# A two-layer hybrid encoder step on eight cores: attention moved behind the other mixer groups, and another rule for spreading the mixer over the feed-forward

## The chip, the cores and the metric

The kernel runs on all eight cores of one Trainium2 chip. Every core does the same program on its own data: two of the sixteen prompt sequences and one of the eight short sample sequences. There is no traffic between the cores. The metric is the time of the slowest core in microseconds (us), as the median of several runs.

## The reference, cut to what matters

```python
D_MODEL, SEQ, DEPTH, DEC_SEQ, D_FF = 1024, 2048, 2, 32, 2816   # CHUNK = 64, WINDOW = 128

def trunk_layer(x, lp, pos0, past):
    h = rmsnorm(x, lp['g_mix'])
    z = h @ lp['w_in']                                    # 1024 -> 2048
    q, k, v, c_b, c_c, c_h, g_u, g_v, p_in = jnp.split(z, split_points(), axis=-1)
    # A: 4 query heads, 2 key heads, each chunk of 64 reads chunks c-2, c-1, c, with sinks
    o_attn = window_attention_prompt(q, k, v, lp['sink'])
    # B: short gated convolution
    o_conv = c_b * causal_dwconv3(c_c * c_h)
    # C: gating inside chunks of 128 positions
    o_gmlp = gelu(g_u) * (W_s @ layernorm(gelu(g_v)) + b)
    # D: trailing means over 2/4/8/16 positions minus the token, then a small linear
    o_pool = multiscale_pool(p_in) * scale
    x = x + jnp.concatenate([o_attn, o_conv, o_gmlp, o_pool], axis=-1) @ lp['w_out']
    up = causal_dwconv3(rmsnorm(x, lp['g_ffn']) @ lp['w_up'])   # 1024 -> 5632
    gate, val = jnp.split(up, 2, axis=-1)
    x = x + (silu(gate) * val) @ lp['w_down']                   # 2816 -> 1024
    return x
```

Two such layers are followed by a last rmsnorm. Besides y, the newest keys, values and convolution rows are outputs.

## The kernel before

A core cuts its two prompts into eight units of 512 positions; the sample sequence of 32 positions goes along with unit 7. Activations stand transposed (features on partitions, positions along the row), so that a projection is a chain of matmuls of 128x128 weights on 512 columns. Units are taken in pairs, and the chain of stages is unit 0 layer 0, unit 1 layer 0, unit 0 layer 1, unit 1 layer 1, unit 2 layer 0 and so on: 16 entries. The program emits for each step i the mixer of entry i (`stage_M`), the feed-forward of entry i-1 (`stage_F`) and the norm ahead of the next feed-forward (`stage_N`), and the three are meant to run side by side. The first mixer runs alone (below: the opening), and the last feed-forward too.

A **feed-forward** has two parts. The up-projection makes 22 blocks j, each of 16 matmuls (`psb<-hnF,wsF`), and each block then passes ScalarE (three scaled copies, one silu), VectorE (three multiply-adds on `cc`) and GpSimd (one add into `cc`, one product into `act`). The down-projection makes 8 output tiles of 22 matmuls each (`psb<-act,wsF`), in two halves of 11, and each tile ends in one VectorE add into `xT`. All 22 `act` tiles must be there before the second half of the first tile.

A **mixer** has its norm (`sq`, `rst`, `hnM`), rotary q and k, the two gMLP projections and the gating (`bsrS`, `vlnb`: two GpSimd steps for each of four blocks, then a small matmul group), attention in four query blocks (`kT,qab` scores, VectorE maximum L873, ScalarE exp into `Pf`, VectorE normalisation into `Pn` L889, transposes `ident_bf,Pn`, ScalarE copy `PT`, matmul `PT,vtm`), the convolution group, the pooling group, and last the output projection (`psb<-mixT,wsM`, 64 matmuls). In the code before, the groups are written in the order gMLP, attention, convolution, pooling.

What sets the order of the instructions on each engine is a planner, `Sched`. Each operation carries the span of its stage in virtual time: a feed-forward has (i-1, i), the mixer beside it (i-1, i-1+VM). `_virtual` puts the operations of one span at even distances by their planned durations, in the order in which they are written. `_schedule` then builds the engines' queues: of the ready operations it takes the one that can start first, and among equals the one of the smallest virtual time. A mixer operation also may not go ahead of the TensorE operation of the feed-forward that stands 0.15 (`LEAD`) before it in virtual time. Engines and queues are strictly in order, so a late operation holds up all that stands behind it on its engine.

Weights are converted once: the first use of a tile is a GpSimd-queue load from float32, stored back as bf16 by the SyncE queue (`im_u`, `im_d`, `im_m`), and later uses load that copy from the SyncE queue. The feed-forward has 4 weight buffers, the mixer 3, and there are 8 PSUM banks.

Of the kernel before, what the change touches and what calls it, by code (L numbers as in the profile page):

```python
# [8 lines left out]
AF = mybir.ActivationFunctionType  # L9
# [21 lines left out]
VM = 0.85  # L31
# [11 lines left out]
class Sched:  # L43
# [7 lines left out]
    LEAD = 0.15  # L51
    NB = 8
# [50 lines left out]
    def _virtual(self):  # L103
# [317 lines left out]
def build_program():  # L421
# [47 lines left out]
    with es:  # L469
# [66 lines left out]
        def emit(S, assign):  # L536
# [41 lines left out]
            def VC(out, in_, reads, writes, n, psum=False):  # L578
                V(lambda e: e.tensor_copy(out=out, in_=in_), reads, writes, n, "tt", psum)  # L579
# [126 lines left out]
            def stage_M(un, l):  # L706
# [130 lines left out]

                for sg in segs:
# [96 lines left out]
                assert len(segs) == 1  # L935
                sg = segs[0]
                n, c0 = sg["n"], sg["c0"]
                first = (not sg["s"]) and sg["t0"] == 0
                pk2 = [("pp", 0), ("pp", 1)]
                nk2 = [("pp", 0), ("pp", 1)]  # L940
                if sg["s"]:
                    for hf in range(2):
                        S.dma("sp", lambda e, hf=hf: e.dma_start(out=pp[:, hf, 13:15], in_=st_conv[l][:, hf * 128:(hf + 1) * 128].rearrange("t p -> p t"),
                                                                allow_slow_non_contiguous=True), f"d_sconv{hf}", writes=[("pp", hf)])
                elif first:
                    V(lambda e: e.memset(pp[:, :, 13:15], 0.0), [], pk2, 4)
                else:
                    VC(pp[:, :, 13:15], phalo[l][:], [("phalo", l)], pk2, 4)
                for hf in range(2):
                    bh, bhk = proj(un, wch, wchk, hf * 128, tw)  # L950
                    A(SC[3][:, 0:tw], bh[:, 0:tw], AF.Copy, [bhk], ["S3"], tw)
                    bc_, bck = proj(un, wcc, wcck, hf * 128, tw)
                    TT(pp[:, hf, 15:15 + tw], bc_[:, 0:tw], SC[3][:, 0:tw], ALU.mult, [bck, "S3"], [("pp", hf)], tw, psum=True)
                    cwb = C_CONV + hf * 3
                    V(lambda e, hf=hf, cwb=cwb: e.tensor_scalar(out=SC[4][:, 0:tw], in0=pp[:, hf, 15:15 + tw], scalar1=col(l, cwb, 2), scalar2=None, op0=ALU.mult),
                      [("pp", hf), "colt"], ["S4"], tw // 2, "ts")
                    for tap in (1, 0):
                        STT(SC[4][:, 0:tw], pp[:, hf, 13 + tap:13 + tap + tw], col(l, cwb, tap), SC[4][:, 0:tw], ALU.mult, ALU.add,
                            [("pp", hf), "colt", "S4"], ["S4"], tw)
                    bb, bbk = proj(un, wcb, wcbk, hf * 128, tw)  # L960
                    TT(mixT[:, 2 + hf, 0:tw], bb[:, 0:tw], SC[4][:, 0:tw], ALU.mult, [bbk, "S4"], [("mix" + sf, 2 + hf)], tw, psum=True)
                if sg["last"]:
                    VC(cstg[:].rearrange("p t h -> p h t"), pp[:, :, 13 + tw:15 + tw], pk2, ["cstg"], 4)
                    dst = o_sconv[0][l] if sg["s"] else o_pconv[sg["b"]][l]
                    state_out_T(cstg[:].rearrange("p t h -> p (t h)"), 4, ["cstg"], dst)
                else:
                    VC(phalo[l][:], pp[:, :, 13 + tw:15 + tw], pk2, [("phalo", l)], 4)

                wp, wpk = yield ("m", l * NMT + 7)
                if sg["s"]:  # L970
                    for hf in range(2):
                        S.dma("sp", lambda e, hf=hf: e.dma_start(out=pp[:, hf, 0:15], in_=st_pool[l][:, hf * 128:(hf + 1) * 128].rearrange("t p -> p t"),
                                                                allow_slow_non_contiguous=True), f"d_spool{hf}", writes=[("pp", hf)])
                elif first:
                    V(lambda e: e.memset(pp[:, :, 0:15], 0.0), [], nk2, 30)
                else:
                    VC(pp[:, :, 0:15], pinh[l][:], [("pinh", l)], nk2, 30)
# [290 lines left out]
```

How the kernel before makes its waits and increments, by code:

```python
            def body(e):  # L1206
                for it in S.prog[eng_name]:
                    if it[0] == "wait":
                        e.wait_ge(sems[it[1]], it[2])
                    else:
                        ins = it[1](e)
                        ins.then_inc(sems[it[2]], it[3])
```

## Time and profile before

| | |
|---|---|
| median of 3 runs | 3463.34 us (3458.59 to 3466.28) |
| the profiled execution | 3453.72 us, span of the slowest core 3452.2 us |
| spans of the eight cores | 3439.2 to 3452.2 us |
| TensorE busy | 2982.0 us (86%) |
| VectorE, ScalarE, GpSimd busy | 2088.2, 1815.0, 1284.5 us |
| mean granted TensorE clock | 0.949 to 0.956 by core |

The profile is a page for the slowest core and a trace that can be asked further. Steps below are named by the feed-forward in them, counted from 0 to 15; their edges are the first up-projection matmul, the first down-projection matmul, and the first up-projection matmul of the next step. "Busy" adds the durations of an engine's instructions in a stretch.

### The profile page before, as it was taken

How to read it: one execution, taken by the hardware profiler on the slowest of the kernel's cores; microseconds unless marked ns; L12 is line 12 of the kernel's file. 1: busy time of each engine (PE TensorE's matmuls, PEld its weight loads, DVE VectorE, ACT ScalarE, POOL GpSimd, SP SyncE). 2: the span in 40 equal slices, each digit the busy share in tenths (PEclk: the TensorE clock that was granted, in tenths of full speed). 3: DMA queues.
4: the chain of work that ended last, by engine and by line, in shares of the span. 5: the costliest groups of instructions: out<-in, count | busy, mean ns of one | idle time of the engine just before them, and what ended most of it. 6: DMA issues, size and time to landing. Idle time of an engine off the chain costs nothing.

```text
span 3452.2 us, 57144 instructions; the slowest of 8 cores (3439.2 to 3452.2 us)
## 1 busy us (share of the span) xinstructions
PE 2982.0 (86%) x15812; PEld 1376.6 (40%) x15812; DVE 2088.2 (60%) x4470; ACT 1815.0 (53%) x3561; POOL 1284.5 (37%) x1481
## 2 busy tenths in 40 slices
PE   2688789787898898989899898999899898888997
PEld 1233334333344343434444343444444344443443
DVE  1485374752757657474765757485866747647573
ACT  1364273642736646473655647373745737537372
POOL 0244153441433415243442515242442425514362
PEclk9799999898999999999999999999999898998998
DMA  8567756677345343434445343435444242342443
GB/s 170 126 153 172 188 138 171 154 193 189 117 140 173 93 151 110 143 100 147 156 126 178 111 146 115 137 114 155 154 130 151 95 131 93 104 119 77 117 153 101
DMA packets 188534, 473.75 MB, mean 137 GB/s; under 512 B 49314, under 2 KB 52160, under 8 KB 188096
## 3 DMA queue, kind: packets, MB, share of 16 engines
q1 hardware_dynamic: 173504, 422.51, 38.7%
q0 software_dynamic: 14720, 47.59, 8.7%
q8 instruction: 136, 2.23, 0.3%
q14 instruction: 174, 1.43, 0.2%
HBM read 452.48 MB, written 65.12 MB: 150 GB/s over the span
## 4 chain that ended last, share of the span: by engine, by line
PE 55%; DVE 17%; issue 9%; ACT 9%; DMA 4%; POOL 4%; SPq 1%; DVEq 0%; ACTq 0%; POOLq 0%
PE psb L585 54%; DVE cc L573 4%; ACT L562 2%; ACT cc L562 2%; POOL scr L576 2%; DVE scr L570 2%; DVE hnM L573 1%; DVE scr L573 1%; DMA wsF<-wd 1%; DMA y_p<-scr 1%; DVE Pn L889 1%; SPq L687 1%; POOL cc L576 1%; ACT ct L562 1%; DMA im_d<-wsF 1%
## 5 line engine op out<-in xcount | busy, mean ns | idle before, releaser
L585 PE MATMUL psb<-hnF,wsF 128*128 128x512 bf16 x5632 | 1359.8, 393 | 74.8 <-DVE fhalo L579 20.1
L573 DVE SCALAR_TENSOR_TENSOR cc<-psb,coltS,cc 128x510 f32<-128x510 f32 (+3 forms) x1188 | 807.0, 689 | 294.4 <-ACT ct L562 123.6
L585 PEld LDWEIGHTS psb<-hnF,wsF 128*128 128x128 bf16 x5632 | 545.8, 100 | 754.6 <-issue 195.0
L585 PE MATMUL psb<-act,wsF 128*128 128x512 bf16 x2816 | 637.5, 386 | 43.0 <-DMA wsF<-wd 15.4
L562 ACT ACTIVATE cc<-psb,coltS 128x512 f32<-128x512 f32 (+1 forms) x792 | 497.1, 640 | 324.5 <-PE psb L585 315.2
L576 POOL TENSOR_TENSOR cc<-cc,ct 128x511 f32<-128x511 f32 (+1 forms) x396 | 464.1, 1172 | 373.7 <-DVE fhalo L579 211.5
L576 POOL TENSOR_TENSOR act<-cc 128x512 bf16<-128x512 f32 x352 | 457.0, 1304 | 276.0 <-ACT cc L562 224.7
L570 DVE TENSOR_TENSOR xT<-psb,xT 128x512 f32<-128x512 f32 (+1 forms) x288 | 179.1, 633 | 573.0 <-PE psb L585 571.7
L585 PE MATMUL psb<-hnM,wsM 128*128 128x512 bf16 x1664 | 411.1, 394 | 57.6 <-DVE scr L751 14.3
L576 POOL TENSOR_TENSOR cc<-cc,hcon 128x4 f32<-128x4 f32 x264 | 58.3, 221 | 1054.5 <-DVE fhalo L579 873.5
L585 PEld LDWEIGHTS psb<-act,wsF 128*128 128x128 bf16 x2816 | 274.9, 99 | 382.6 <-issue 71.6
L562 ACT ACTIVATE sq<-xT 128x512 bf16<-128x512 f32 (+1 forms) x288 | 163.2, 582 | 473.7 <-DVE xT L570 255.8
L562 ACT ACT_TABLE_LOAD x242 | 310.5, 1283 | 31.0 <-PE psb L585 17.2
L562 ACT ACTIVATE cc<-cc 128x512 f32<-128x512 f32 (+1 forms) x396 | 225.7, 582 | 113.9 <-POOL cc L576 87.3
L585 PEld LDWEIGHTS psb<-hnM,wsM 128*128 128x128 bf16 x1664 | 160.7, 100 | 271.6 <-issue 109.9
L562 ACT ACTIVATE ct<-psb,coltS 128x511 f32<-128x511 f32 (+1 forms) x396 | 252.7, 638 | 25.7 <-POOL cc L576 25.4
L585 PE MATMUL psb<-mixT,wsM 128*128 128x512 bf16 x1024 | 243.7, 387 | 11.5 <-ACT mixT L562 4.8
L562 ACT ACTIVATE sq<-psb 128x512 bf16<-128x512 f32 (+1 forms) x66 | 38.9, 594 | 276.7 <-PE psb L1117 276.2
L585 PEld LDWEIGHTS psb<-mixT,wsM 128*128 128x128 bf16 x1024 | 99.4, 99 | 132.8 <-issue 26.5
L889 DVE TENSOR_SCALAR Pn<-Pf,ast 128x192 bf16<-128x192 f32 (+3 forms) x260 | 116.5, 448 | 26.9 <-DVE ast L886 0.3
L562 ACT ACTIVATE Pf<-psb,ast 128x192 f32<-128x192 f32 (+3 forms) x260 | 107.2, 412 | 37.3 <-DVE Pn L889 20.2
L585 PE MATMUL psb<-sq,ones_bf 128*128 128x512 bf16 (+1 forms) x288 | 95.6, 366 | 23.4 <-ACT sq L562 18.9
(149 smaller groups left out, 2561.8 us busy)
## 6 DMA issues: line engine op xcount, KB each, us to landing
wsF<-im_u SPq DMA_DIRECT2D x308, 512.0 KB, 3.7
wsM<-im_m SPq DMA_DIRECT2D x168, 512.0 KB, 4.0
wsF<-im_d SPq DMA_DIRECT2D x224, 352.0 KB, 3.0
wsF<-wu POOLq DMA_DIRECT2D x44, 512.0 KB, 9.4
im_u<-wsF SPq DMA_DIRECT2D x44, 512.0 KB, 8.0
io<-x_p SPq DMA_DIRECT2D x64, 256.0 KB, 5.4
y_p<-scr SPq DMA_DIRECT2D x64, 256.0 KB, 3.5
wsM<-wm POOLq DMA_DIRECT2D x24, 512.0 KB, 8.2
```

The lines of the kernel that those rows point to most:

```text
L562: S.op("act", lambda e: e.activation(out=out, in_=in_, func=func, **kw), reads=reads, writes=writes, dur=d, tset=tset)
L570: V(lambda e: e.tensor_tensor(out=out, in0=in0, in1=in1, op=op), reads, writes, n, "tt", psum)
L573: V(lambda e: e.scalar_tensor_tensor(out=out, in0=in0, scalar=scalar, in1=in1, op0=op0, op1=op1), reads, writes, n, "stt", psum)
L576: S.op("pool", lambda e: e.tensor_tensor(out=out, in0=in0, in1=in1, op=op), reads=reads, writes=writes, dur=0.2 + n * 0.0021, part=part)
L585: ins = e.matmul(o, lhsT=l_, rhs=r_, start=st, stop=sp_)
L687: S.dma("sp", lambda e, st=st, src=src, r0=sg["t0"] + tb * 128, nt=nt, half=half: e.dma_start(out=st[0:nt, 0:512], in_=src[r0:r0 + nt, hal ...
L889: e.tensor_scalar(out=pn[0:nqx, eo, hh, w[0]:w[1]], in0=pf[0:nqx, eo, 0:nk], scalar1=st_[0:nqx, eo, 3:4], scalar2=None, op0=ALU.mult),
```

## The change

The mixer's code for the convolution and pooling groups moves from behind attention to ahead of it; nothing in that code is altered, and the operations of the program stay the same. The moved block is 81 lines, of which the first stand here. The planner's spacing changes too. In a span that holds a feed-forward, only TensorE operations now count for the distances. A paced mixer is spread by its own durations as before, but its first quarter (FA = 0.25) is stretched over 0.66 (UPS) of its span and its other three quarters stand in the rest. VM goes from 0.85 to 0.88.

```diff
-VM = 0.85
+VM = 0.88
...
+    FA = 0.25
+    UPS = 0.66
...
-            tot = sum(o["dur"] for o in g) + 1e-9
+            lead = any(o["prio"] == 1 for o in g)
+            wt = [o["dur"] if o["eng"] == "pe" or not lead else 0.0 for o in g]
+            tot = sum(wt) + 1e-9
             acc = 0.0
-            for o in g:
-                o["vt"] = v0 + (v1 - v0) * acc / tot
-                acc += o["dur"]
+            for o, w in zip(g, wt):
+                f = acc / tot
+                if o["paced"]:
+                    f = f / self.FA * self.UPS if f < self.FA else self.UPS + (f - self.FA) / (1.0 - self.FA) * (1.0 - self.UPS)
+                o["vt"] = v0 + (v1 - v0) * f
+                acc += w
...
                     TT(mixT[:, 4:6, col0:col0 + nt], i0_, ubuf[:, :, col0:col0 + nt], ALU.mult,
                        [bk, ("u" + sf, 0), ("u" + sf, 1)], [("mix" + sf, 4), ("mix" + sf, 5)], 2 * nt, psum=True)
+
+                wcb, wcbk = yield ("m", l * NMT + 4)
+                wcc, wcck = yield ("m", l * NMT + 5)
+                wch, wchk = yield ("m", l * NMT + 6)
...
                 for sg in segs:
                     n, c0 = sg["n"], sg["c0"]
...
-                wcb, wcbk = yield ("m", l * NMT + 4)
-                wcc, wcck = yield ("m", l * NMT + 5)
-                wch, wchk = yield ("m", l * NMT + 6)
...
                 MIX = [("mix" + sf, c) for c in range(8)]
```

**TensorE, middle of the up-projection of step 5.** `hnF,wsF` are up-projection matmuls, `hnM,wsM` and `wsM,hnM` mixer projections, `kT,qab`, `ident_bf,Pn` and `PT,vtm` the three attention groups. In the kernel before, after up-projection matmul 208 of 352:

```order
L585 MATMUL psb<-kT,qab 128x192 x4
L585 MATMUL psb<-hnF,wsF 128x512 x8
L585 MATMUL psb<-ident_bf,Pn 128x128 x8
L585 MATMUL psb<-hnF,wsF 128x512 x8
L585 MATMUL psb<-PT,vtm 64x256 x4
L585 MATMUL psb<-hnM,wsM 128x512 x8
```

In the changed kernel, after matmul 144 and as far as 264 (line numbers are 7 higher there):

```order
L592 MATMUL psb<-hnM,wsM 128x512 x9
L592 MATMUL psb<-hnF,wsF 128x512 x8
L592 MATMUL psb<-hnM,wsM 128x512 x8
L592 MATMUL psb<-hnF,wsF 128x512 x72
L592 MATMUL psb<-hnM,wsM 128x512 x8
L592 MATMUL psb<-hnF,wsF 128x512 x24
L592 MATMUL psb<-hnM,wsM 128x512 x8
L592 MATMUL psb<-hnF,wsF 128x512 x16
```

Attention has left the up-projection, and longer runs of up-projection blocks stand alone.

**TensorE, down-projection of step 5.** `act,wsF` are its matmuls, `mixT,wsM` the output projection, `bsrS` and `wmTS,vlnb` the gMLP gating. Before, attention, gating, convolution and pooling are done by then, and it ends:

```order
L585 MATMUL psb<-act,wsF 128x512 x11
L585 MATMUL psb<-mixT,wsM 128x512 x24
L585 MATMUL psb<-sq,ones_bf 128x512 x2
...
L585 MATMUL psb<-act,wsF 128x512 x11
L585 MATMUL psb<-sq,ones_bf 128x512
L585 MATMUL psb<-act,wsF 128x512 x143
```

Changed, at the edge between the two projections, in attention, and at the end:

```order
L592 MATMUL psb<-hnF,wsF 128x512 x8
L592 MATMUL psb<-hnM,wsM 128x512 x16
L592 MATMUL psb<-bsrS 128x256
...
L592 MATMUL psb<-ident_bf,Pn 128x128 x8
L592 MATMUL psb<-kT,qab 128x192 x2
L592 MATMUL psb<-act,wsF 128x512 x11
...
L592 MATMUL psb<-act,wsF 128x512 x11
L592 MATMUL psb<-mixT,wsM 128x512 x24
...
L592 MATMUL psb<-act,wsF 128x512 x11
L592 MATMUL psb<-sq,ones_bf 128x512
L592 MATMUL psb<-act,wsF 128x512 x22
```

The output projection stands behind 143 of the 176 down-projection matmuls instead of behind 22, and 33 instead of 154 follow it.

**VectorE, end of step 5.** `xT<-psb,xT` are the adds after output and down-projection tiles, `hnF` the norm that the next up-projection reads. Before:

```order
L570 TENSOR_TENSOR xT<-psb,xT 128x512
L570 TENSOR_TENSOR hcon<-fhalo,coltS 128x44
L570 TENSOR_TENSOR hcon<-hcon,htmp 128x44
L570 TENSOR_TENSOR hcon<-fhalo,coltS 128x44
L570 TENSOR_TENSOR xT<-psb,xT 128x512 x9
L573 SCALAR_TENSOR_TENSOR hnF<-xT,coltS,rst 128x512 x8
L570 TENSOR_TENSOR xT<-psb,xT 128x512 x6
```

Changed:

```order
L577 TENSOR_TENSOR xT<-psb,xT 128x512
L586 CAST mixT<-psb 128x2x128
L586 COPY vtm<-vtm 128x128
L577 TENSOR_TENSOR xT<-psb,xT 128x512 x9
L580 SCALAR_TENSOR_TENSOR hnF<-xT,coltS,rst 128x512 x8
L577 TENSOR_TENSOR xT<-psb,xT 128x512
```

One down-projection tile, not six, is left behind the norm.

## Rows read from the trace of the kernel before

**Rows 1.** The page: TensorE's busy time, then its granted clock in 40 slices.

```profile
PE 2982.0 (86%) x15812; PEld 1376.6 (40%) x15812; DVE 2088.2 (60%) x4470; ACT 1815.0 (53%) x3561; POOL 1284.5 (37%) x1481
...
PEclk9799999898999999999999999999999898998998
```

**Rows 2.** Busy time by stretch: up- and down-projection of steps 0, 2, 5; up-projection of 15.

```profile
core 0: us, PE busy (x) PEld busy (x) DVE busy (x) ACT busy (x) POOL busy (x), PEclk, DMA share, GB/s
...
178.70:337.40 158.70, 135.65 (x666) 60.35 (x665) 112.35 (x229) 93.87 (x177) 80.44 (x79) 0.94 0.72 165
337.40:405.20 67.80, 49.55 (x204) 19.95 (x203) 15.75 (x24) 8.85 (x14) 11.09 (x18) 0.92 0.90 203
...
597.10:771.00 173.90, 143.91 (x686) 63.16 (x685) 106.62 (x223) 99.37 (x182) 80.48 (x80) 0.90 0.71 173
771.00:840.30 69.30, 49.52 (x202) 21.29 (x201) 14.88 (x25) 6.07 (x10) 9.46 (x15) 0.83 0.82 189
...
1250.30:1382.40 132.10, 120.19 (x615) 54.30 (x614) 98.97 (x212) 91.52 (x170) 64.93 (x72) 0.96 0.38 122
1382.40:1441.30 58.90, 56.30 (x252) 24.70 (x251) 22.39 (x34) 13.28 (x21) 10.87 (x11) 0.97 0.45 138
...
3286.50:3380.60 94.10, 90.26 (x725) 45.49 (x724) 73.34 (x223) 74.73 (x192) 68.44 (x122) 0.98 0.44 141
```

**Rows 3.** The same view, first to last attention matmul: steps 1, 5, 11; all fifteen.

```profile
453.70:502.20 48.50, 38.88 (x200) 15.90 (x200) 36.86 (x93) 38.84 (x86) 22.04 (x26) 0.89 0.42 133
...
1297.60:1348.90 51.30, 41.50 (x214) 16.81 (x214) 38.76 (x92) 40.35 (x89) 24.07 (x29) 0.90 0.25 81
...
2473.20:2521.40 48.20, 43.47 (x238) 19.17 (x238) 40.34 (x98) 42.04 (x90) 23.29 (x27) 0.93 0.32 109
...
sum 822.60, PE 667.84 PEld 282.34 DVE 612.17 ACT 648.18 POOL 370.21; mean PE 44.52 PEld 18.82 DVE 40.81 ACT 43.21 POOL 24.68
```

**Rows 4.** TensorE's timeline in step 5: start, duration, what, idle before.

```profile
1308.26 3.48 PE L585 MATMUL psb<-hnF,wsF 128*128 128x512 bf16 x8 [0.31 <-ACT Pf L562]
...
1315.55 1.01 PE L585 MATMUL psb<-ident_bf,Pn 128*128 128x128 bf16 x8 [2.93 <-DVE mixT L570]
...
1352.25 1.89 PE L585 MATMUL psb<-hnF,wsF 128*128 128x512 bf16 x8
...
1410.26 31.03 PE L585 MATMUL psb<-act,wsF 128*128 128x512 bf16 x143
```

**Rows 5.** Groups by shape in step 5's up-projection: busy us, mean ns.

```profile
L889 DVE TENSOR_SCALAR Pn<-Pf,ast 128x192 bf16<-128x192 f32 x16 | 8.9, 554 | 1.7
L955 DVE TENSOR_SCALAR scr<-pp,coltS 128x512 f32<-128x512 f32 x2 | 2.1, 1044 | 0.1
L813 DVE TENSOR_SCALAR gv<-gv,mv,lnr 128x256 f32<-128x256 f32 x4 | 2.3, 641 | 0.0
L562 ACT ACT_TABLE_LOAD x13 | 16.7, 1283 | 0.2
L576 POOL TENSOR_TENSOR gv<-gv,bcS 128x256 f32<-128x256 f32 x4 | 3.0, 749 | 0.5 <-DVE gv L813 0.5
L576 POOL TENSOR_TENSOR vlnb<-gv,bcS 128x256 bf16<-128x256 f32 x4 | 2.9, 729 | 0.5 <-DVE Pn L889 0.2
```

**Rows 6.** Timelines of ScalarE and VectorE, the norm's end in step 5.

```profile
1415.74 0.69 ACT L562 ACTIVATE rst<-psb,coltS 128x512 f32<-128x512 f32 x1
1416.52 0.63 ACT L562 ACTIVATE rst<-rst 128x512 f32<-128x512 f32 x1
...
1417.25 5.39 DVE L573 SCALAR_TENSOR_TENSOR hnF<-xT,coltS,rst 128x512 bf16<-128x512 f32 x8 [3.66 <-ACT rst L562]
```

**Rows 7.** The opening: busy time over its attention; `Pn` by shape, 115 to 128 us.

```profile
91.20:127.90 36.70, 28.25 (x190) 14.52 (x190) 23.78 (x74) 20.12 (x64) 8.07 (x12) 0.81 0.55 127
...
L889 DVE TENSOR_SCALAR Pn<-Pf,ast 128x192 bf16<-128x192 f32 x6 | 1.9, 320 | 0.6
```

More of the change, by code:

```diff
@@ new lines, in stage_M @@
+                if sg["s"]:
+                    for hf in range(2):
+                        S.dma("sp", lambda e, hf=hf: e.dma_start(out=pp[:, hf, 13:15], in_=st_conv[l][:, hf * 128:(hf + 1) * 128].rearrange("t p -> p t"),
+                                                                allow_slow_non_contiguous=True), f"d_sconv{hf}", writes=[("pp", hf)])
+                elif first:
+                    V(lambda e: e.memset(pp[:, :, 13:15], 0.0), [], pk2, 4)
+                else:
+                    VC(pp[:, :, 13:15], phalo[l][:], [("phalo", l)], pk2, 4)
@@ new lines, in stage_M @@
+                for hf in range(2):
+                    bh, bhk = proj(un, wch, wchk, hf * 128, tw)
+                    A(SC[3][:, 0:tw], bh[:, 0:tw], AF.Copy, [bhk], ["S3"], tw)
+                    bc_, bck = proj(un, wcc, wcck, hf * 128, tw)
+                    TT(pp[:, hf, 15:15 + tw], bc_[:, 0:tw], SC[3][:, 0:tw], ALU.mult, [bck, "S3"], [("pp", hf)], tw, psum=True)
+                    cwb = C_CONV + hf * 3
+                    V(lambda e, hf=hf, cwb=cwb: e.tensor_scalar(out=SC[4][:, 0:tw], in0=pp[:, hf, 15:15 + tw], scalar1=col(l, cwb, 2), scalar2=None, op0=ALU.mult),
+                      [("pp", hf), "colt"], ["S4"], tw // 2, "ts")
+                    for tap in (1, 0):
+                        STT(SC[4][:, 0:tw], pp[:, hf, 13 + tap:13 + tap + tw], col(l, cwb, tap), SC[4][:, 0:tw], ALU.mult, ALU.add,
+                            [("pp", hf), "colt", "S4"], ["S4"], tw)
+                    bb, bbk = proj(un, wcb, wcbk, hf * 128, tw)
+                    TT(mixT[:, 2 + hf, 0:tw], bb[:, 0:tw], SC[4][:, 0:tw], ALU.mult, [bbk, "S4"], [("mix" + sf, 2 + hf)], tw, psum=True)
@@ new lines, in stage_M @@
+                if sg["last"]:
+                    VC(cstg[:].rearrange("p t h -> p h t"), pp[:, :, 13 + tw:15 + tw], pk2, ["cstg"], 4)
+                    dst = o_sconv[0][l] if sg["s"] else o_pconv[sg["b"]][l]
+                    state_out_T(cstg[:].rearrange("p t h -> p (t h)"), 4, ["cstg"], dst)
+                else:
+                    VC(phalo[l][:], pp[:, :, 13 + tw:15 + tw], pk2, [("phalo", l)], 4)
+                wp, wpk = yield ("m", l * NMT + 7)
+                if sg["s"]:
+                    for hf in range(2):
+                        S.dma("sp", lambda e, hf=hf: e.dma_start(out=pp[:, hf, 0:15], in_=st_pool[l][:, hf * 128:(hf + 1) * 128].rearrange("t p -> p t"),
+                                                                allow_slow_non_contiguous=True), f"d_spool{hf}", writes=[("pp", hf)])
+                elif first:
+                    V(lambda e: e.memset(pp[:, :, 0:15], 0.0), [], nk2, 30)
+                else:
+                    VC(pp[:, :, 0:15], pinh[l][:], [("pinh", l)], nk2, 30)
@@ L838, in stage_M @@
+                if sg["last"]:
+                    VC(pstg[:].rearrange("p t h -> p h t"), pp[:, :, tw:tw + 15], nk2, ["pstg"], 30)
+                    dst = o_spool[0][l] if sg["s"] else o_ppool[sg["b"]][l]
+                    state_out_T(pstg[:].rearrange("p t h -> p (t h)"), 30, ["pstg"], dst)
+                else:
+                    VC(pinh[l][:], pp[:, :, tw:tw + 15], nk2, [("pinh", l)], 30)
                 for sg in segs:
@@ L941, in stage_M @@
[L941 to L977, printed above, removed]
```

74 lines of the change are left out of this document (34 added, 40 removed).

## The prediction

> **What bounds the kernel now.** I read the page first. TensorE is busy 2982.0 of 3452.2 us, none of the others over 60%, and the granted clock is at or near full in nearly all slices [rows 1]. So TensorE's work, in order, sets the time, and a change in the order of the work can only gain in two places: where TensorE waits (470 us in all), and where it runs at the lower of its two clock levels.
>
> Then I cut the run into its steps [rows 2]. Step 5 stands for the ten ordinary ones (1 and 3 to 11): up-projection 132.1 us with TensorE busy 120.2, VectorE 99.0, ScalarE 91.5; down-projection 58.9 us with TensorE busy 56.3, VectorE 22.4, ScalarE 13.3. Thus 11.9 us of waits stand in the first part and 2.6 in the second, and the helpers' work is piled on the first. The last step shows an up-projection with no mixer beside it: 94.1 us, TensorE busy 90.3, clock 0.98. The feed-forward alone hardly makes TensorE wait.
>
> The next view puts the loss at one place. From the first to the last attention matmul, the 15 windows hold 822.6 us with TensorE busy 667.8, so 154.8 us of waits; in step 5 it is 51.3 less 41.5 [rows 3]. Over the ten ordinary windows (first and last of them in the rows) the waits sum to 84.9 us, 8.5 a step. The clock there is 0.89 to 0.93. What that costs in busy time is one less the clock, times busy: 4.2 us in step 5, 43 us over the ten, 4.3 a step. The timeline shows both: 2.93 us of waiting for VectorE, and an up-projection group of 8 matmuls in 3.48 us where the usual is 1.89 [rows 4], so 1.2 GHz in place of 2.4 after a series of short waits. The opposite case is the end of the down-projection: 143 matmuls in 31.03 us, 217 ns each, full clock, nothing else to do [rows 4]. Attention shares VectorE and ScalarE with the convolution of the up-projection, while both stand nearly idle beside the down-projection.
>
> **What the change moves.** Counted in the two orders, as matmuls of 512 columns, an ordinary step had some 163 of 236 mixer matmuls ahead of the down-projection, and has 96 to 116 now. Attention stands between down-projection matmuls 22 to 44 and 132 to 143. TensorE's own work is unchanged, so all terms are waits and clock.
>
> (a) *Removed*, a step: 8.5 us of waits and 4.3 of clock in attention's window, and 2.1 us of waits between it and the down-projection (my sum of the timeline's idle times over the ten steps). Together 14.9.
>
> (b) *The up-projection left behind.* It has fewer fillers; per block of 16 matmuls (3.5 us at 217 ns) the helpers need less than that, as step 15 shows: 3.8 us of waits and 0.98 of clock in 22 blocks plus the sample's. I keep the 4.4 us that ordinary steps lose before attention. Cost nothing; the cover is the in-order slack of three helpers, and without it I would lose what (a) gains.
>
> (c) *The edge between the projections*, a new place for the gMLP gating. In the changed order 16 mixer matmuls (3.5 us) stand between the last up-projection block and the first gating group. That group needs the last block's two early VectorE steps, then in VectorE's queue the convolution's product, L955 at 1.04 us, another multiply-add and one L813 at 0.64, then GpSimd 0.75 and 0.73 [rows 5]. I get about 7.8 us from the end of the block against 3.5 of cover: 4.3 of waiting, about 1 more at the second group. The third multiply-add of the last block is queued behind all four L813 and the convolution, so `act` 21 comes at about 16.6 us, where TensorE asks for it at 15.4. From below this could be 2.5 us (if gv is ready early, as before, where the gating's waits are already in the 8.5), from above 7. I take 5.5.
>
> (d) *Attention beside the down-projection.* Its 29 us of VectorE work (8 maxima, 16 `Pn`, the small steps, 7 adds) stands beside about 38 us of TensorE work: 121 down matmuls at 217 ns, 16 more projections, 8 us of attention. Between scores and transposes of a block I count 9 to 11 us of other TensorE work against 7 to 8.5 us of chain; the cover holds, by little in the second block. The opening bounds it from above: attention with hardly a feed-forward beside it, 36.7 us with TensorE busy 28.3, so 8.5 us of waits and clock 0.81 [rows 7]. From below: 0. I take 2.5, nearer to none because 26 us of down matmuls fill what was empty there.
>
> The `Pn` step takes 554 ns beside the up-projection and 320 ns in the opening, where GpSimd is nearly idle [rows 5, 7]; I left the saving of 16 x 0.23 = 3.7 us of VectorE out of the sum. The Trainium skill (SBUF — State Buffer, Who interferes with whom) says that VectorE in its two-port modes and GpSimd lock each other out for whole instructions. By that rule the saving is real wherever GpSimd rests, and (d) would be 1 rather than 2.5, some 20 us less in all; the two rows agree with it.
>
> (e) *The end of the step.* The next up-projection needs `hnF`. From the last `sq` matmul: 0.69 and 0.63 us on ScalarE, then 5.39 us for eight chunks [rows 6], first chunk after 2.4 us, last after 7.1. Now 22 down matmuls (4.8 us) cover this, 11 in a few steps, where 143 did. The next block eats a chunk in 0.43 us, so it wants the last at 7.8: just covered, or 1.7 us late with 11. The last down add and with it half of the final transposes in layer-1 steps stand behind the norm, 1 to 2 us. I take 1.
>
> What would hurt here is a table load in that chain: 1283 ns on the trace, 13 in step 5's up-projection [rows 5]; I take it as done during the `sq` matmul. The Trainium skill (ScalarE: Activation LUTs, What ACT_TABLE_LOAD costs) gives a change of set about 1.38 us of drain besides, 2.66 in all. No gap of that length shows in this trace; by the page, (e) would be some 1.4 higher and the sum 21 us worse.
>
> (f) *Clock* around the new waits: 0.5 to 4.5 (at the opening's 0.81 over some 30 us of busy time, more); I take 1.
>
> Ordinary step: 14.9 out, 5.5 + 2.5 + 1 + 1 = 10 in, so -5. Ten of them: -50 us. Steps 12 to 14 carry the sample too; there attention's windows lose 14.6 us of waits and 7.5 of clock each, and with 15 put back I take -7: -21. Steps 0 and 2 convert weights and are short of DMA: shares of 0.72 and 0.90 in step 0, at 165 and 203 GB/s [rows 2], so 40 MB in 226 us; at 203 GB/s they need 197, and step 2's 43 MB need 213 of 243. TensorE waits 18 and 20 us in their down-projections. With mixer work there the loads get time, while the up-projection asks for them faster. Bounds: 0 and -30 each; I take -12 each: -24. The opening and last step stay; the opening's order differs by a few rows: ±5, 0.
>
> Sum: -95 us. The profiled execution (3453.7) becomes 3359; the median lies 10 us above it, so 3463 - 95 = 3368.
>
> **Rivals.**
> - *Full gain.* GpSimd's silence speeds VectorE and gating is early: (c) 4, (d) 1, (e) 0.5, (f) 1, so -8.4 x 10 - 10 x 3 - 26 - 30 = -170: 3293. For it: the `Pn` rows and the covers above. Against it: the edge, where three engines' queues meet.
> - *The waits only change places.* (c) 7, (d) 4.5, (e) 1.5, (f) 2, nothing from DMA: 3463. The order might also hardly do what the words say, since the planner picks by earliest start; but attention did move in all ordinary steps, so this needs the waits themselves.
> - *Slower, by a late serial chain.* Attention, output projection, norm and the next block are now one chain with 33 matmuls behind it. If attention waits as in the opening (8.5) and the clock falls with it (4.5), then 5.5 + 8.5 + 1 + 4.5 = 19.5 comes in for 14.9: +4.6 x 13 = +60, less 24: 3499. It decides once the new losses pass 17 us a step. For it: the opening's row. Against it: there the fillers were absent.
>
> **How the numbers follow.** Forecast 0.60 (own range 3320 to 3430), full gain 0.20, places only 0.07, slower 0.13. A measurement of this kernel can tell about 0.2%, 7 us. Faster 0.80, same 0.07, slower 0.13. The range takes in the forecast and the full gain, 3290 to 3455, and leaves out 2 in 10.
>
> **What would show it.** Right: ordinary steps 5 us shorter on the mean; step 5 with an up-projection near 110 us and at most 5 us of waits, and a down-projection near 76 where 132.1 and 58.9 stand now; attention's window at a clock over 0.93 with under 4 us of waits; table loads down from 242 to about 171, counted in ScalarE's order. (c) shows as waits of TensorE for `vlnb` just after the last up-projection block, (e) as waits for `hnF`. Wrong: waits on `Pn` and `PT` over 8 us a step, a clock at 0.85 there, or down-projections in which TensorE waits for `wsF` or `wsM`.

## The result, and the profile after

The changed kernel takes 3255.2 us (median; 3254.3 the fastest) against 3463.3 for the kernel before in the same session: a ratio of 0.9405 with a 95% interval of 0.9381 to 0.9429, or 206 us less by the ratio. The prediction said 3368, so the direction was right and the gain was more than twice the forecast, outside the range and even beyond the rival of the full gain (3293). Some executions on this chip grant the cores of one die a lower clock throughout; the medians and ratios here and below leave them out.

The page of the changed kernel, slowest core, which answers to [rows 1]: busy time, granted clock in 40 slices, and the table loads.

```profile
span 3252.7 us, 57639 instructions; the slowest of 8 cores (3241.6 to 3252.7 us)
...
PE 2894.4 (89%) x15812; PEld 1361.4 (42%) x15812; DVE 2056.8 (63%) x4470; ACT 1735.1 (53%) x3490; POOL 1312.5 (40%) x1481
...
PEclk9898899898999999999999999999999999999998
...
L569 ACT ACT_TABLE_LOAD x171 | 219.4, 1283 | 40.2 <-DVE ast L967 12.2
```

The work is the same 15812 matmuls. The span fell by 199.5 us: TensorE waits 358 us instead of 470 (112 less), and its busy time is 88 us less. Cut by steps as below, 65 of these 88 are clock: busy time by one less the granted clock sums to 141 us before and 76 after. The other 23 are busy time that this cut does not assign. The same stretches as [rows 2], for steps 0, 2 and 5 (stretch; its length; busy time of PE, PEld, DVE, ACT, POOL; clock; DMA share; GB/s):

```profile
171.30:317.90 146.60, 119.18 (x555) 53.04 (x556) 94.88 (x185) 79.72 (x136) 71.41 (x70) 0.91 0.76 167
317.90:410.90 93.00, 70.69 (x320) 29.82 (x318) 33.94 (x70) 26.45 (x58) 20.21 (x27) 0.89 0.76 175
591.50:744.70 153.20, 120.62 (x560) 52.34 (x559) 87.26 (x184) 82.57 (x141) 69.61 (x70) 0.88 0.76 183
744.70:828.30 83.60, 68.24 (x329) 31.55 (x328) 34.78 (x65) 23.14 (x52) 19.91 (x25) 0.92 0.73 171
1202.60:1309.30 106.70, 102.54 (x514) 47.31 (x514) 85.28 (x162) 75.93 (x119) 65.49 (x70) 1.00 0.43 140
1309.30:1380.50 71.20, 68.01 (x349) 29.69 (x349) 37.96 (x88) 27.05 (x69) 13.35 (x13) 0.98 0.42 130
```

Step 5 went from 191.0 to 177.9 us, its up-projection from 132.1 to 106.7 with 4.2 us of waits where there were 11.9, its down-projection from 58.9 to 71.2 with 3.2. Cut in this way over the whole run ("wait" is the length less TensorE's busy time, "clock" is busy time by one less the granted clock; us per step, means):

| steps | before: length, wait, clock | after: length, wait, clock | difference | forecast |
|---|---|---|---|---|
| ordinary, 1 and 3 to 11 | 195.8, 17.0, 5.4 | 182.5, 9.2, 1.3 | -13.3 x 10 = -133 | -50 |
| with the sample, 12 to 14 | 226.9, 29.1, 11.8 | 204.2, 17.0, 2.5 | -22.7 x 3 = -68 | -21 |
| 0 and 2 together | 469.3, 91.0, 34.8 | 476.3, 97.7, 38.5 | +7 | -24 |
| opening and step 15 | 344.4 | 338.6 | -6 | 0 |

The attention windows, as in [rows 3], step 5, then all fifteen:

```profile
1320.90:1355.50 34.60, 31.41 (x183) 13.93 (x183) 21.37 (x60) 17.41 (x54) 8.71 (x8) 1.00 0.38 111
...
sum 514.40, PE 437.98 PEld 196.22 DVE 345.91 ACT 273.82 POOL 149.70; mean PE 29.20 PEld 13.08 DVE 23.06 ACT 18.25 POOL 9.98
```

They hold 514.4 us with 76.4 of waits, where 822.6 held 154.8; in the ten ordinary ones the waits went from 8.5 to 3.2 a step.

TensorE at the edge between the projections and in attention, step 5 (start, duration, what, idle before and its releaser), which answers to [rows 4]:

```profile
1301.46 1.89 PE L592 MATMUL psb<-hnF,wsF 128*128 128x512 bf16 x8
1303.19 3.62 PE L592 MATMUL psb<-hnM,wsM 128*128 128x512 bf16 x16
1307.77 0.26 PE L592 MATMUL psb<-bsrS 2*128 2x256 bf16 x1 [0.96 <-DVE mixT L577]
...
1308.69 0.26 PE L592 MATMUL psb<-bsrS 2*128 2x256 bf16 x1 [0.42 <-DVE fhalo L586]
...
1309.32 4.09 PE L592 MATMUL psb<-act,wsF 128*128 128x512 bf16 x11
...
1337.02 0.38 PE L592 MATMUL psb<-ident_bf,Pn 128*128 128x128 bf16 x4 [1.38 <-DVE Pn L977]
1339.10 0.38 PE L592 MATMUL psb<-ident_bf,Pn 128*128 128x128 bf16 x4 [1.70 <-DVE ast L577]
```

The edge costs 1.38 us of waits and, behind them, a granted clock of 0.60 (4.09 us for 11 matmuls that take 2.54 elsewhere); the two waits in attention cost 3.08.

### The profile page after: what moved, and what is told of

Same layout as the page of the kernel before. It is cut to its first block, busy times and chain, and to the rows that moved or that the text cites. A ratio compares the mean times of both kernels' runs of the same rounds, so it can differ in the third digit from the quotient of the medians.

```text
span 3252.7 us, 57639 instructions; the slowest of 8 cores (3241.6 to 3252.7 us)
## 1 busy us (share of the span) xinstructions
PE 2894.4 (89%) x15812; PEld 1361.4 (42%) x15812; DVE 2056.8 (63%) x4470; ACT 1735.1 (53%) x3490; POOL 1312.5 (40%) x1481
## 4 chain that ended last, share of the span: by engine, by line
PE 59%; DVE 16%; issue 11%; ACT 6%; DMA 3%; POOL 2%; SPq 2%; DVEq 1%; ACTq 0%; POOLq 0%
PE psb L592 58%; DVE cc L580 5%; ACT cc L569 2%; ACT L569 1%; DVE Pn L977 1%; DVE scr L580 1%; DVE hnM L580 1%; SPq L694 1%; POOL cc L583 1%; DVE scr L577 1%; ACT ct L569 1%; DMA wsF<-wd 1%; PE psb L701 1%; DVE gv L820 1%; DMA wsF<-wu 1%
## 5 line engine op out<-in xcount | busy, mean ns | idle before, releaser
L592 PE MATMUL psb<-hnF,wsF 128*128 128x512 bf16 x5632 | 1307.0, 384 | 76.2 <-DVE fhalo L586 26.7
L592 PE MATMUL psb<-act,wsF 128*128 128x512 bf16 x2816 | 668.9, 390 | 18.0 <-DMA wsF<-wd 9.2
L583 POOL TENSOR_TENSOR cc<-cc,ct 128x511 f32<-128x511 f32 (+1 forms) x396 | 472.7, 1194 | 360.6 <-DVE fhalo L586 266.9
L592 PE MATMUL psb<-hnM,wsM 128*128 128x512 bf16 x1664 | 400.2, 385 | 34.9 <-DVE hnM L580 16.0
L583 POOL TENSOR_TENSOR cc<-cc,hcon 128x4 f32<-128x4 f32 x264 | 65.0, 246 | 818.6 <-DVE fhalo L586 777.5
L977 DVE TENSOR_SCALAR Pn<-Pf,ast 128x192 bf16<-128x192 f32 (+3 forms) x260 | 114.2, 439 | 29.1 <-DVE Pn L977 2.3
L583 POOL TENSOR_TENSOR scr<-pp 64x526 f32<-64x526 f32 (+3 forms) x54 | 52.7, 976 | 189.7 <-ACT pp L569 184.8
L580 DVE SCALAR_TENSOR_TENSOR hnM<-xT,coltS,rst 128x512 bf16<-128x512 f32 x128 | 115.7, 959 | 20.5 <-ACT rst L569 20.4
```

Source lines behind the costliest of these rows:

```text
L580: V(lambda e: e.scalar_tensor_tensor(out=out, in0=in0, scalar=scalar, in1=in1, op0=op0, op1=op1), reads, writes, n, "stt", psum)
L583: S.op("pool", lambda e: e.tensor_tensor(out=out, in0=in0, in1=in1, op=op), reads=reads, writes=writes, dur=0.2 + n * 0.0021, part=part)
L592: ins = e.matmul(o, lhsT=l_, rhs=r_, start=st, stop=sp_)
L977: e.tensor_scalar(out=pn[0:nqx, eo, hh, w[0]:w[1]], in0=pf[0:nqx, eo, 0:nk], scalar1=st_[0:nqx, eo, 3:4], scalar2=None, op0=ALU.mult),
```

## The experiments

What had to be told apart was whether the gain is one of spacing (a lighter up-projection, whatever has left it), of attention's place alone, or of the table loads, 71 fewer. Twelve kernels ran. Their times are medians, their ratios are to the kernel before on the same chip, and differences in us between kernels of different sessions are taken from the ratios.

**Each half of the change alone.** e1 is the changed kernel with the convolution and pooling groups put back behind attention, so that attention comes earlier in the mixer:

```diff
-                wcb, wcbk = yield ("m", l * NMT + 4)
...   (the moved block)
                 for sg in segs:
                     n, c0 = sg["n"], sg["c0"]
...
+                wcb, wcbk = yield ("m", l * NMT + 4)
...
                 MIX = [("mix" + sf, c) for c in range(8)]
```

> The changed kernel with the moved block put back: attention written ahead of the convolution and pooling groups, the new spacing kept. In an ordinary step attention then starts just ahead of the down-projection and ends at down matmul 44 to 55, and the output projection comes at 165 instead of 143. Theory 1 (the loss before was attention sharing VectorE and ScalarE with the feed-forward's convolution; whatever takes it beside the down-projection wins): most of the gain stays, 3275 to 3310, and what is lost is lost at the end of the step, where only 11 down matmuls cover the norm, seen as waits for hnF of 2 to 3 us a step. Theory 2 (the order of the groups itself matters, the long chains must come last): 3350 or more. Theory 3 (table loads carry the gain; planned changes of set are 172 here, 171 in the changed kernel): as the changed kernel, 3260.

Measured 3355.3 us, ratio 0.9708 (0.9689 to 0.9727): not the 3275 to 3310 of theory 1, but the "3350 or more" of theory 2. e2 is the other half, the kernel before with only that block moved ahead of attention (the same diff the other way round, on the kernel before).

> The kernel before with the block moved and nothing else: old spacing, VM 0.85. Attention stands in the second half of the up-projection (matmul 224 to 352) in place of 136 to 240. Theory 1: nothing to gain, since attention still shares the helpers with the convolution: 3440 to 3480. Theory 2: a third of the gain or more, 3400 or less. Theory 3 (256 planned changes of set, 242 before): 14 x 1.28 us more on ScalarE, 3465 to 3485.

Measured 3440.5, ratio 0.9950 (0.9932 to 0.9968). Spacing alone gives 101 us and the move alone 17, against 206 for both: they work together. In e1 attention begins 16 matmuls before the end of the up-projection and stands across the edge. Step 5 of e1, TensorE:

```profile
1314.63 0.34 PE L592 MATMUL psb<-kT,qab 64*128 64x192 bf16 x4
1314.90 2.55 PE L592 MATMUL psb<-act,wsF 128*128 128x512 bf16 x11
...
1319.41 0.57 PE L592 MATMUL psb<-kT,qab 64*128 64x192 bf16 x4 [1.69 <-DVE fhalo L586]
1321.53 0.26 PE L592 MATMUL psb<-bsrS 2*128 2x256 bf16 x1 [1.55 <-POOL vlnb L583]
...
1325.01 0.37 PE L592 MATMUL psb<-bsrS 2*128 2x256 bf16 x1 [2.98 <-ACT Pf L569]
...
1328.23 0.37 PE L592 MATMUL psb<-bsrS 2*128 2x256 bf16 x1 [1.33 <-DVE ast L886]
```

Here the waits are what I had feared for the changed kernel: 9.1 us in this window, with the last block's steps, the gating and attention's chain in the same three queues. The up-projection of e1 is even shorter (101.7 us in the mean), and the down-projection gives it back (10.4 us of waits, 5.1 of clock).

**Even spacing.** e3 keeps the moved block and lets the mixer spread evenly:

```diff
-    UPS = 0.66
+    UPS = 0.25
```

> The changed kernel with UPS equal to FA (0.25): the feed-forward spaced by TensorE's time, attention last, but the mixer spread evenly over its 0.88. Attention runs from up matmul 290 to 304 to down matmul 77 to 88, so about a third of it is still beside the convolution, and 145 to 150 of 236 mixer matmuls are ahead of the down-projection (96 to 116 in the changed kernel, 163 before). Theory 1: between the two kernels, 3310 to 3360, the attention window with 4 to 6 us of waits a step. If the mixer's other work beside the up-projection costs nothing, nearer to 3290. Theory 3 (229 changes of set): 3430.

Measured 3345.2, ratio 0.9686 (0.9664 to 0.9707). Attention begins after up-projection matmul 288 of 352 in step 5 and again stands across the edge: 6.8 us of waits a step there, ordinary steps of 188.6.

**Old spacing in steps 0 and 2.** My forecast for the two converting steps had the wrong sign, so e4 is the changed kernel with the old spacing and the old 0.85 in these two only:

```diff
-            wt = [o["dur"] if o["eng"] == "pe" or not lead else 0.0 for o in g]
+            wt = [o["dur"] if o["eng"] == "pe" or not lead or o["conv"] else 0.0 for o in g]
...
-                if o["paced"]:
+                if o["paced"] and not o["conv"]:
...
+                S.conv = i in (1, 3)
...
-                    S.span = (i - 1.0, i - 1.0 + VM)
+                    S.span = (i - 1.0, i - 1.0 + (0.85 if S.conv else VM))
```

> The changed kernel, but steps 0 and 2, which convert the weights, use the old spacing (even by all engines' durations, 0.85). Step 0 took 226.3 us before and 239.6 in the changed kernel, step 2 243.0 and 236.7, where I had forecast 12 us less for each. If the new spacing starves the conversion (mixer loads and stores among the down-projection's, up-projection blocks waiting for the GpSimd-queue loads), both go back to about their old time, step 0 13 us shorter, step 2 6 longer: 3245 to 3258. If step 0's loss came from elsewhere (the opening's different end), no gain: 3262 to 3270.

Measured 3241.6, ratio 0.9378 (0.9362 to 0.9395), the fastest complete kernel of the study and a little below the expected range. It lies 9 us below the changed one by the two ratios and 14 by the two times, but the intervals overlap, so the steps say more than the times. Step 0 takes 227.3 instead of 239.6 us, step 2 239.3 instead of 236.7, and ordinary steps stay at 182.5. So the new spacing costs 12 us in step 0 and gives back 3 in step 2.

**Table loads.** In e5 (on the kernel before) and e6 (on the changed one) silu and gelu are replaced by a copy, in the same order of instructions, which leaves those two functions out of the computation:

```diff
-                    A(c_[:, 0, 0:tw], c_[:, 0, 0:tw], AF.Silu, [CK[0]], [CK[0]], tw, tset="silu")
+                    A(c_[:, 0, 0:tw], c_[:, 0, 0:tw], AF.Copy, [CK[0]], [CK[0]], tw, tset="silu")
...   (the same for the two gelus)
```

> The kernel before, same order of instructions, but the silu of the feed-forward and both gelus of the gating are plain copies, so that only the ln/exp table is ever needed and nearly all 242 table loads (310 us of ScalarE) fall away. Theory 3 (table loads between silu and exp are what the attention window loses its time on): a large gain, 150 us or more, attention windows with under 4 us of waits a step. Theory 1 (VectorE and ScalarE work of two kinds in one stretch, tables only a part of it): 30 to 90 us. If VectorE alone is the bound there: under 20.

> The same in the changed kernel (171 loads, 219 us of ScalarE). Theory 3: its gain is what is left of the 200 us of the change, so little, under 20, and the two kernels then stand within 60 us of each other. Theory 1: 10 to 40, and the two kernels still stand 130 us or more apart.

One table load is left in each. e5's profiled execution takes 3416.2 us, 41 below the 3457.1 of before beside it (no interval; one execution). e6 takes 3226.8, ratio 0.9339 (0.9323 to 0.9355), 23 below the changed kernel. Without nearly all loads the two kernels still lie 188 us apart, so the 71 loads less explain some 18 of the 206 us. And e5's attention still waits 8.4 us a step, where the table-load theory wanted less than 4.

**Lighter VectorE.** e7 and e8 shorten the third multiply-add of each up-projection block from some 510 columns to 8, so the convolution's third tap is left out on most columns:

```diff
-STT(c_[:, 1, c0 + 2:c0 + n], pt[1][:, c0:c0 + n - 2], tapv[:, 1, j, 0:1], c_[:, 1, c0 + 2:c0 + n], ...
+STT(c_[:, 1, c0 + 2:c0 + 10], pt[1][:, c0:c0 + 8], tapv[:, 1, j, 0:1], c_[:, 1, c0 + 2:c0 + 10], ...
```

> The kernel before, same order, with the third VectorE multiply-add of every up-projection block on 8 columns in place of 510 (the convolution's oldest tap of the value half is left out for nearly all positions): about 0.55 us less for each of 352 blocks, 190 us of VectorE. Theory 1: VectorE is part of the overload in the attention window: 60 to 130 us faster, the clock in the windows up from 0.89 to 0.95. If ScalarE and its table loads are the bound there: under 30.

> The same in the changed kernel, whose up-projections have 5 us of waits left in an ordinary step and no attention. Theory 1: 10 to 40 us, less than half of what the kernel before gains. If the up-projection of the changed kernel is bound by VectorE after all: 80 or more.

e7: 3390.3, ratio 0.9810 (0.9796 to 0.9825), 66 us less than before. e8: 3196.5, ratio 0.9246 (0.9231 to 0.9262), 55 us less than the changed kernel. I had expected e8 to gain less than half of what e7 gains, and that was wrong. An ordinary step gains 4.5 us in e7 and 3.5 in e8, where the waits of the up-projection go from 4.9 to 1.8 us. So VectorE is still most of what the up-projection of the changed kernel waits for. e7 says one thing more: its attention windows wait 8.1 us a step, against 8.5 before. Neither the table loads (e5) nor the length of this VectorE step is what attention waits for beside the up-projection. That it waits there for its own chain in queues that it shares with the blocks is my reading; no run takes that chain apart.

**How much, and where.** The last four are e4 with one number changed each. e9 and e10 alter the share of the mixer that stands beside the up-projection. e11 and e12 alter the end of its span, and with it how closely the whole mixer is packed:

```diff
-    FA = 0.25
+    FA = 0.40          e9;  0.15 in e10
...
-VM = 0.88
+VM = 0.96              e11; 0.80 in e12
```

> The kernel of run e4 (changed spacing, old spacing in steps 0 and 2) with FA = 0.40 in place of 0.25: some 128 mixer matmuls stand ahead of the down-projection in an ordinary step (about 101 in the changed kernel, 148 with even spacing), while attention still stands wholly beside the down-projection. Theory 1 (what costs is every helper step of the mixer that stands beside the up-projection, attention's or not: between e3 and the changed kernel an ordinary step lost 6.1 us for 47 matmuls, 0.13 us each): 3.5 us a step more, 13 steps, so 3280 to 3295 against 3243. Theory 2 (what costs is attention beside the up-projection and nothing else): within 10 us of 3243.

> As e9 with FA = 0.15: some 75 mixer matmuls ahead of the down-projection, the output projection behind 143 to 165 of its 176 matmuls. Theory 1: the up-projection loses another 3 us a step, and the waits beside the down-projection grow by less: 3200 to 3235. Theory 2 (attention's place only): within 10 us of 3243. A third theory (the end of the step, the prediction's term (e), is at its limit with 22 to 33 matmuls behind the output projection): the 11 to 22 left no longer cover the norm, 2 to 4 us a step: 3260 to 3290.

> As e4 with VM = 0.96 in place of 0.88: the output projection stands behind all 176 matmuls of the down-projection, with nothing behind it but the next up-projection. It prices term (e). If the chain at the end is as I summed it (0.7 and 0.6 us on ScalarE, first chunk 1.7 to 2.4 us, last chunk at 7.1 us against a block that eats one in 0.43 us), the next up-projection starts 4 to 6 us late in each of 13 steps and runs its first block at the lower clock: 3243 + 60 to 100 = 3300 to 3345. Against it: the step also moves 35 mixer matmuls out of the up-projection, worth some 4 us a step by theory 1, so a price below 4 us for the end would show as no change or a gain.

> As e4 with VM = 0.80: attention begins at the first down-projection matmul, the output projection stands behind 88 to 99 of 176, so 77 to 88 matmuls follow it, and some 128 mixer matmuls stand ahead of the down-projection. If the end of the step already costs nothing in the changed kernel (its trace shows no wait there), the longer cover brings nothing and the time is that of e9, 3280 to 3295. If the end costs something that the trace hides (clock, queues), this comes out below e9 by over 10 us.

Measured: e9 3249.1 (its profiled execution, no interval); e10 3269.5, ratio 0.9444 (0.9404 to 0.9484); e11 3315.3, ratio 0.9555 (0.9513 to 0.9596); e12 3327.7, ratio 0.9605 (0.9577 to 0.9634). The cores of e10 to e12 differ by 38 to 57 us in one execution, with the clock (0.943 to 0.963 in e12): in the traces of four cores of e10 and of two each of e11 and e12 it stands at 0.81 for 125 to 440 us in all. The times of these three kernels contain that. The other cores span 3233 to 3250 us in e10, 3283 to 3298 in e11 and 3287 to 3306 in e12. So I compare ordinary steps, of core 1, 1 and 6, those with the highest clock. All kernels whose order differs stand in one table, sorted by where attention begins in step 5 (in other steps it can be one or two groups of 11 matmuls off); 352 matmuls are the whole up-projection and 176 the whole down-projection:

| kernel | attention begins after | down matmuls behind the output projection | waits in attention, us a step | ordinary step, us |
|---|---|---|---|---|
| before | up 136 | 154 | 8.5 | 195.8 |
| e2 | up 224 | 165 | 10.6 | 195.9 |
| e3 | up 288 | 66 | 6.8 | 188.6 |
| e1 | up 336 | 11 | 7.9 | 191.4 |
| e12 | down 0 | 88 | 6.6 | 186.0 |
| e9 | down 11 | 44 | 2.9 | 181.0 |
| after, e4 | down 33 | 33 | 3.2, 3.1 | 182.5, 182.5 |
| e10 | down 44 | 22 | 3.1 | 182.3 |
| e11 | down 77 | 0 | 2.9 | 186.7 |

What follows. (1) The waits in attention halve between e12 and e9. From e9 to e10 a quarter of the mixer moves from one projection to the other (140 against 78 mixer matmuls ahead of the down-projection in step 5) and the step changes by no more than 1.5 us. The theory that every mixer step beside the up-projection costs (3280 to 3295 for e9, 3200 to 3235 for e10) has fallen; attention's place counts for more. (2) e12 missed both its expectations: it should have equalled e9, and is 5 us a step worse with nearly the same mixer share (141 against 140 matmuls). (3) With nothing behind the output projection (e11) an ordinary step is over 4 us longer than in e4 and e10: behind the output projection TensorE waits 4.8 us a step in e11, 0.3 in e10 and 0.0 in the changed kernel. That is as my sum of the chain said for one step; the total of e11 lies in its range of 3300 to 3345 only by the cores of lower clock.

The first matmul of attention doesn't sort the steps by itself. In e12 five of the ten ordinary steps begin attention behind 11 down matmuls, as nine of e9's ten do, and three of the five still wait 7.0 to 7.9 us, where those of e9 wait 2.7 to 4.1. In these three only 22 down matmuls stand between the first scores and the first transposes; in the other two, which wait 3.5 and 3.6 us, 33 do, and in eight of e9's nine 33 to 55. Nor does that number sort them alone: four steps of e12 that begin at down 0 with 33 wait 6.7 to 8.2 us, and the ninth of e9, with 22, waits 2.9. TensorE of e12 in step 3, which is such a case:

```profile
935.24 2.55 PE L593 MATMUL psb<-act,wsF 128*128 128x512 bf16 x11
...
943.87 0.48 PE L593 MATMUL psb<-kT,qab 64*128 64x192 bf16 x2 [2.29 <-ACT Pf L570]
...
946.46 4.11 PE L593 MATMUL psb<-act,wsF 128*128 128x512 bf16 x11 [0.93 <-POOL act L584]
```

VM = 0.80 packs attention more closely besides moving it, so the distance from the edge and the down matmuls inside attention were not told apart.

e12 also shows what waits at the edge. TensorE, then ScalarE, then GpSimd, step 5:

```profile
1339.17 0.34 PE L593 MATMUL psb<-kT,qab 64*128 64x192 bf16 x2
...
1349.03 0.47 PE L593 MATMUL psb<-kT,qab 64*128 64x192 bf16 x2 [0.87 <-ACT Pf L570]
1354.41 0.58 PE L593 MATMUL psb<-pooled,wpbS 128*128 128x512 bf16 x1 [4.91 <-DVE Pn L978]
1354.79 4.52 PE L593 MATMUL psb<-act,wsF 128*128 128x512 bf16 x11
```

```profile
1343.87 0.63 ACT L570 ACTIVATE cc<-cc 128x512 f32<-128x512 f32 x1 [3.69 <-POOL cc L584]
1344.52 1.28 ACT L570 ACT_TABLE_LOAD   x1
1345.81 0.30 ACT L570 ACTIVATE ast<-ast,coltS 128x2 f32<-128x2 f32 x1
...
1346.59 0.41 ACT L570 ACTIVATE Pf<-psb,ast 128x192 f32<-128x192 f32 x1
```

```profile
1338.47 2.26 POOL L584 TENSOR_TENSOR scr<-pp 64x526 f32<-64x526 f32 x2 [0.94 <-ACT pp L570]
1340.87 1.06 POOL L584 TENSOR_TENSOR scr<-scr 64x524 f32<-64x524 f32 x1
1342.07 1.06 POOL L584 TENSOR_TENSOR scr<-pp 128x526 f32<-128x526 f32 x1
1343.09 0.69 POOL L584 TENSOR_TENSOR cc<-cc,hcon 128x4 f32<-128x4 f32 x1
```

The first scores end at 1339.5, the first exp starts at 1346.6. It stands in ScalarE's queue behind the silu of the last up-projection block (1343.87), which had waited 3.69 us for GpSimd, where four pooling steps stood ahead of that block's `cc<-cc,hcon`; then comes a table load. In step 5 of e9 the same silu waits 3.74 us for GpSimd in the same way, and attention loses less than half of what it loses here: there the delay has cover. I read this from the traces; a kernel with only the pooling steps displaced was not tried.

The end of the step without cover, e11 in step 5 (its slowest core):

```profile
1405.63 0.38 PE L593 MATMUL psb<-sq,ones_bf 128*128 128x512 bf16 x1 [1.08 <-DVE xT L578]
1406.35 0.38 PE L593 MATMUL psb<-sq,ones_bf 128*128 128x512 bf16 x1 [0.34 <-ACT sq L570]
1408.90 1.01 PE L593 MATMUL psb<-sq,ones_bf 128*128 128x512 bf16 x2 [2.17 <-ACT sq L570]
1409.71 1.91 PE L593 MATMUL psb<-hnF,wsF 128*128 128x512 bf16 x4
```

3.6 us of waits, then four matmuls at 478 ns, the lower clock level.

## Why the prediction was wrong in size, point by point

**(a) What is removed: right.** I took out 10.6 us of waits and 4.3 of clock from an ordinary step. The up-projection's waits fell from 15.2 to 4.9 us in the mean, and its clock loss from 5.1 to 0.2: 15.2 measured against 14.9. I had read the clock of the ten attention windows from three of them as 0.89 to 0.93; it runs from 0.82 to 0.94, but the 43 us that I took from it hold.

**(b) The up-projection left behind: right.** I kept 4.4 us of waits and charged nothing; 4.9 are left in it, the gating at the edge included. e8 says whose they are: with VectorE's work shortened, 1.8 are left.

**(c) The edge: the failed step.** I put back 5.5 us (bounds 2.5 to 7) for the gating. Step 5 shows 1.38, and the mean from the last up-projection block to the first down matmul is 0.45 us over the ten ordinary steps, six of which show none: below my lower bound. What failed was the start of the chain. I let the convolution's product and the multiply-add behind it follow the end of the last block; VectorE in the changed kernel:

```profile
1300.70 0.69 DVE L577 TENSOR_TENSOR pp<-psb,scr 128x512 f32<-128x512 f32 x1 [0.67 <-ACT scr L569]
1301.49 1.09 DVE L868 TENSOR_SCALAR scr<-pp,coltS 128x512 f32<-128x512 f32 x1
1302.69 0.75 DVE L580 SCALAR_TENSOR_TENSOR scr<-pp,coltS,scr 128x512 f32<-128x512 f32 x1
1303.36 2.33 DVE L820 TENSOR_SCALAR gv<-gv,mv,lnr 128x256 f32<-128x256 f32 x4
```

```profile
1303.91 0.77 POOL L583 TENSOR_TENSOR gv<-gv,bcS 128x256 f32<-128x256 f32 x1 [1.61 <-DVE gv L820]
1304.82 0.72 POOL L583 TENSOR_TENSOR vlnb<-gv,bcS 128x256 bf16<-128x256 f32 x1
```

The product (`pp<-psb,scr`) starts 2.7 us before the last block ends (1303.35), because it hangs on mixer projections ahead of that block, and the gating's input is there at 1305.54, 2.2 us behind the block's end where I had 7.8. The two waits that remain in step 5 are for VectorE (`mixT`, the convolution's last step, and `fhalo`), not for `vlnb` as I had said they would show. The place I feared exists all the same, in another order: e1 pays 9.1 us in step 5's attention window for gating and attention together at the edge, and e12 6.6 a step for attention alone. That is close to my rival of a slower kernel, which put 8.5 us on attention; e9, the changed kernel and e10 keep the two apart.

**(d) Attention beside the down-projection: right.** Forecast 2.5, measured 3.2 of waits. The `Pn` step runs as two kinds of instruction here:

```profile
1334.70 2.06 DVE L977 TENSOR_SCALAR Pn<-Pf,ast 128x192 bf16<-128x192 f32 x2
1339.40 0.74 DVE L977 TENSOR_SCALAR Pn<-Pf,ast 128x192 bf16<-128x192 f32 x2
```

```profile
1331.75 4.90 POOL L583 TENSOR_TENSOR scr<-scr 128x524 f32<-128x524 f32 x4 [0.69 <-DVE ast L577]
```

The pair at 1334.70 takes over a microsecond each while GpSimd's pooling runs (1331.75 to 1336.65), the pair at 1339.40 takes 0.37 each once it is done. This agrees with the Trainium skill (SBUF — State Buffer, Who interferes with whom), where VectorE in its two-port modes and GpSimd exclude each other. The mean of the 16 is still 484 ns, since the pooling now stands beside the first of them; so the saving I left out, 3.7 us of VectorE a step, came by less than a third.

**(e) The end of the step: a little too dear.** Forecast 1; behind the output projection no ordinary step waits. The `rst` steps and `hnF`:

```profile
1376.04 0.69 ACT L569 ACTIVATE rst<-psb,coltS 128x512 f32<-128x512 f32 x1 [1.38 <-PE psb L592]
1376.82 0.63 ACT L569 ACTIVATE rst<-rst 128x512 f32<-128x512 f32 x1
```

```profile
1377.55 5.39 DVE L580 SCALAR_TENSOR_TENSOR hnF<-xT,coltS,rst 128x512 bf16<-128x512 f32 x8 [1.02 <-ACT rst L569]
```

The next up-projection starts at 1380.52 without waiting. The durations are those of [rows 6], the cover of 33 matmuls was enough, and e11 prices it: 4.8 us of waits a step once it is gone. The drain that the Trainium skill (ScalarE: Activation LUTs, What ACT_TABLE_LOAD costs) puts beside each table load would have made this dearer. It doesn't show here: in e12's rows above the load starts 0.02 us after the silu ends, and the next activation 0.01 us after the load.

**(f) Clock.** Forecast 1, measured 1.3 (0.2 in the up-projection, 1.1 in the down-projection).

An ordinary step in short: 15.2 out (14.9 forecast), and put back 10 in the forecast, while the down-projection lost only 3.3 more than before (2.5 of waits, 0.8 of clock). That is 11.9 of the measured 13.3; the other 1.4 is busy time that this cut doesn't assign to the clock. Of the 8 us a step by which the forecast fell short, (c) is 5; the rest is mostly (d) to (f), which together came 1.2 us cheaper, and these 1.4.

**Steps with the sample.** I put back 15 of the 22 us and took 7; they gained 22.7. The 15 was a round number that I had not worked out. In the same cut as above 25.0 us came out and the down-projection lost 3.9 more than before; the edge waits 0.55 us in the mean.

**Steps 0 and 2.** Forecast -24, measured +7: step 0 is 13.3 us longer, outside my bounds of 0 and -30, and step 2 is 6.3 shorter, within them. I expected the loads to profit from a longer down-projection. Instead the waits of step 0 grew from 41.2 to 49.7 us, and the longest are no DMA's. TensorE's waits in step 0 (releaser: us in total, times, longest), changed kernel:

```profile
PE psb L592 <- DVE Pn L977: 10.2, 2, 8.2
PE psb L592 <- ACT sq L569: 9.6, 5, 2.2
PE psb L592 <- DMA wsF<-wd: 5.6, 2, 4.4
```

The waits for down-projection weights did fall (8.9 us before), and attention's chain took more. For step 2 the cause stays open: the changed kernel waits 14.9 us for converted up-projection weights (`wsF<-wu`), e1 only 2.5, and e1's step 2 takes 218.1 us against 236.7 (core against core it is 10 to 19 us). A kernel that takes e1's order in step 2 and e4's elsewhere was not tried.

**The rivals.** *Full gain* had one half of the mechanism right, the early gating; the other, a faster VectorE, gave less than a third. It put back 4 for (c), and came to -8.4 a step. *Only change places* is what e2 does in its ordinary steps (195.9 us). The chance of 0.80 for faster was fair. The range was not: its lower end took in the full gain with 4 us for (c), and no row of before showed that the edge costs as much.

## What to carry to other kernels

When a serial chain of short steps over several helpers is moved, ask where it begins relative to the last work of the stage that it leaves, and how much other work stands between its links. Here attention with 11 or more down matmuls (2.5 us) ahead of it and mostly 33 or more inside it waited 3 us a step. At the edge, or packed more closely just behind it, it waited 6.6, and how much of the rest of the mixer was moved hardly mattered. At the other end leave just the cover that the following chain needs; 22 matmuls (4.8 us) were about as good as 44. And when a new meeting of queues is costed, work out what the first operation in the chain really waits for, before adding everything that stands in its queue.

## What the runs showed of the hardware

A wait can cost more than its length. Behind the 4.91 us in e12 the next 11 matmuls took 4.52 us instead of 2.54 (granted clock 0.56 over them), behind the two short waits at the changed kernel's edge 4.09 (0.60). Behind the waits of 1.38 and 1.70 us in the changed kernel's attention the clock stayed at 1.00 and the next 11 took 2.55. Of the 199.5 us by which the span fell, 112 were waits and 65 clock, so a gain forecast from waits alone would have missed a third or more of it.
